# Expert layers' normalisation: rows loaded earlier, the prompt tile moved ahead of the last value remainder, and the scale and shift of four tiles moved to GpSimd

## The edit

In the expert layers the rows `ln_g` and `ln_b` go to the first 2048 columns of `wide` and are asked for in slice group 29, not after the last gathered row. In group 31 both last gathered rows are added before VectorE's last remainder, and tile 0's gate, residual, statistics and factors, as well as ScalarE's square root and normalisation of it, stand ahead of the last high part and the last remainder. GpSimd waits for that last remainder and then multiplies tiles 0 to 3 by `ln_g` and adds `ln_b`; VectorE does this for tile 4 alone. The norms that end the mixers (n of 0 and 2) keep the old division of the work.

```diff
-    rowsP = [ubuf[1], ubuf[2], gate_rows[:, 0, :], gate_rows[:, 1, :]]
+    rowsP = [wide[:, 0:D], wide[:, D:2 * D], gate_rows[:, 0, :], gate_rows[:, 1, :]]
...
 # VectorE
+            def norm_factors(n, i, gated):
+                part, evac, count = gated(i)
+                V.scalar_tensor_tensor(halves(x[:, i, :]), halves(x[:, i, :]), ALPHA, part, ALU.mult, ALU.add).then_inc(evac, 1)
+                ve.wait_ge(evac, count)
+                for c in range(2):
+                    do(V.bn_stats(stat[:, 2 * i + c, :], x[:, i, c * 512:(c + 1) * 512]))
+                settle()
+                V.bn_aggr(mv[:, i, :], stat[:, 2 * i:2 * i + 2, :]).then_inc(ln_stats, 1)
+                ve.wait_ge(dev_ready, 2 + n * NT + i + 1)
+                link(V.reciprocal(rstd[:, i:i + 1], rstd[:, i:i + 1]))
+                V.scalar_tensor_tensor(nmr[:, i:i + 1], mv[:, i, 0:1], -1.0, rstd[:, i:i + 1], ALU.mult, ALU.mult).then_inc(ln_factors, 1)
+
+            def norm_last(n, rows):
+                t = NT - 1
+                ve.wait_ge(ln_normed, n * NT + NT)
+                link(V.tensor_tensor(x[:, t, :], x[:, t, :], rows[0], ALU.mult))
+                ve.wait_ge(x_tile, (n + 1) * (NT - 1))
+                V.tensor_tensor(x[:, t, :], x[:, t, :], rows[1], ALU.add).then_inc(x_ready, 1)
+                ve.wait_ge(x_ready, n + 2)
...
-                    while added < (share + before) // 2:
+                    while added < (HK if hs == 31 else (share + before) // 2):
                         add_expert(added)
                         added += 1
+                    if hs == 31:
+                        ve.wait_ge(rows_loaded, 48 * (2 * l + 2))
+                        ve.wait_ge(acc_done, HK * (l + 1))
+                        norm_factors(2 * l + 1, 0, gated)
                     low(2 * hs + 1)
...
-                ve.wait_ge(acc_done, HK * (l + 1))
...
-                layer_norm(2 * l + 1, rowsP, gated)
+                for t in range(1, NT):
+                    norm_factors(2 * l + 1, t, gated)
+                norm_last(2 * l + 1, rowsP)
...
 # ScalarE
+                    if hs == 29:
+                        act.wait_ge(wf_ready, l * 32 + 30)
+                        load_norms(2 * l + 1, rowsP[0], rowsP[1])
+                    if hs == 31:
+                        normalise(2 * l + 1, 0)
                     high(NU_T + 2 * hs + 1)
...
-                act.wait_ge(acc_done, HK * (l + 1))
-                load_norms(2 * l + 1, rowsP[0], rowsP[1])
-                layer_norm(2 * l + 1)
+                for t in range(1, NT):
+                    normalise(2 * l + 1, t)
...
 # GpSimd
+            def scale_and_add(n, rows):
+                for t in range(NT - 1):
+                    pool.wait_ge(ln_normed, n * NT + t + 1)
+                    link(G.tensor_tensor(x[:, t, :], x[:, t, :], rows[0], ALU.mult))
                     G.tensor_tensor(x[:, t, :], x[:, t, :], rows[1], ALU.add).then_inc(x_tile, 1)
...
-                layer_norm(2 * l + 1, rowsP)
+                pool.wait_ge(lo_v, (l + 1) * NV_T)
+                scale_and_add(2 * l + 1, rowsP)
```

More of the change, by code:

```diff
@@ L1023, in modulated, with halves @@
                     last.then_inc(h_evac_v, 1)
+            def halves(z):
+                return z.rearrange("p (c d) -> p c d", c=2)
+            def norm_factors(n, i, gated):
[16 more added lines that the diff above has]
+                ve.wait_ge(x_ready, n + 2)
             def layer_norm(n, rows, gated):
@@ L1028, in layer_norm @@
                 settle()
[L1029 to L1053, removed]
+                for i in range(NT):
+                    norm_factors(n, i, gated)
+                    if i:
+                        ve.wait_ge(ln_normed, n * NT + i)
+                        V.tensor_tensor(x[:, i - 1, :], x[:, i - 1, :], rows[0], ALU.mult).then_inc(x_scaled, 1)
+                norm_last(n, rows)
             def even():
@@ L1419, in add_expert, with gated @@
                         V.scalar_tensor_tensor(acc0[:], ubuf[k % NGAT], A0[:, k:k + 1], acc0[:], ALU.mult, ALU.add).then_inc(acc_done, 1)
+                def gated(t):
+                    if t == 0:
+                        link(V.tensor_tensor(acc0[:], acc0[:], rowsP[2], ALU.mult))
+                        return acc0[:].rearrange("p (c d) -> p c d", c=2), t0_added, l + 1
+                    ve.wait_ge(products, at["vt", l, t - 1])
+                    part = PS[:, 2 * t - 2:2 * t, :]
+                    link(V.tensor_tensor(part, part, rowsP[3].rearrange("p (c d) -> p c d", c=2), ALU.mult))
+                    return part, v_evac, l * 4 + t
                 weigh(0)
@@ L1437, in peer @@
                         added += 1
-                ve.wait_ge(acc_done, HK * (l + 1))
-                def gated(t):
-                    if t == 0:
-                        link(V.tensor_tensor(acc0[:], acc0[:], rowsP[2], ALU.mult))
-                        return acc0[:].rearrange("p (c d) -> p c d", c=2), t0_added, l + 1
-                    ve.wait_ge(products, at["vt", l, t - 1])
-                    part = PS[:, 2 * t - 2:2 * t, :]
-                    link(V.tensor_tensor(part, part, rowsP[3].rearrange("p (c d) -> p c d", c=2), ALU.mult))
-                    return part, v_evac, l * 4 + t
-                layer_norm(2 * l + 1, rowsP, gated)
+                for t in range(1, NT):
+                    norm_factors(2 * l + 1, t, gated)
+                norm_last(2 * l + 1, rowsP)
             def odd():
@@ L1652, in load_gates, with normalise @@
                               gdram[n // 2, n % 2].rearrange("a d -> (a d)").partition_broadcast(P)).then_inc(rows_loaded, 16)
+            def normalise(n, t):
+                act.wait_ge(ln_stats, n * NT + t + 1)
+                S.activation(rstd[:, t:t + 1], mv[:, t, 1:2], ACT.Sqrt, bias=eps[:, 0:1]).then_inc(dev_ready, 1)
+                act.wait_ge(ln_factors, n * NT + t + 1)
+                S.activation(x[:, t, :], x[:, t, :], ACT.Identity, bias=nmr[:, t:t + 1], scale=rstd[:, t:t + 1]).then_inc(ln_normed, 1)
             def layer_norm(n):
                 for t in range(NT):
[L1657 to L1660, removed]
+                    normalise(n, t)
             def deviation(n_var, n):
@@ L2051, in layer_norm @@
                 for t in range(NT - 1):
-                    pool.wait_ge(x_scaled, n * (NT - 1) + t + 1)
+                    pool.wait_ge(x_scaled, n // 2 * (NT - 1) + t + 1)
+                    G.tensor_tensor(x[:, t, :], x[:, t, :], rows[1], ALU.add).then_inc(x_tile, 1)
+            def scale_and_add(n, rows):
+                for t in range(NT - 1):
+                    pool.wait_ge(ln_normed, n * NT + t + 1)
+                    link(G.tensor_tensor(x[:, t, :], x[:, t, :], rows[0], ALU.mult))
                     G.tensor_tensor(x[:, t, :], x[:, t, :], rows[1], ALU.add).then_inc(x_tile, 1)
```

## The program it belongs to

```python
def _layer_norm(x, g, b, eps=1e-5):
    xf = x.astype(jnp.float32)
    mu = xf.mean(-1, keepdims=True)
    var = jnp.square(xf - mu).mean(-1, keepdims=True)
    return ((xf - mu) * lax.rsqrt(var + eps) * g + b).astype(x.dtype)

def _peer(x, w_q, sub_keys, u_tab, v_tab):
    ...
        g = jax.nn.softmax(best, axis=-1)
        act = jax.nn.gelu(jnp.einsum('thkd,td->thk', u_tab[idx], xb).astype(jnp.float32), approximate=False)
        return jnp.einsum('thk,thkd->td', (g * act).astype(xb.dtype), v_tab[idx])
...
# in each layer: x <- LayerNorm(ALPHA * x + gate * peer(x * (1 + scale) + shift)) * ln2_g + ln2_b
```

## Where the time went without the edit

| | us |
|---|---|
| time, median of 3 runs (lowest to highest) | 5082.45 (5081.28 to 5086.05) |
| time of the profiled execution | 5082.14 |
| its span | 5080.4 |
| TensorE matmul busy | 4803.1 (95%) |
| VectorE busy | 3087.3 (61%) |
| ScalarE busy | 1501.2 (30%) |
| GpSimd busy | 1538.9 (30%) |

### Its profile

One profiled execution on the slowest core, in us unless ns is written; L12 is line 12 of the kernel. 1 busy time (PEld: TensorE's weight loads), 2 busy tenths in 40 slices (PEclk: granted clock), 3 DMA queues, 4 the chain that ended last, 5 costly groups with the idle time before them and its releaser, 6 DMA issues. The chain is left out here.

```text
span 5080.4 us, 62511 instructions
## 1 busy us (share of the span) xinstructions
PE 4803.1 (95%) x26019; PEld 4080.5 (80%) x26019; DVE 3087.3 (61%) x4731; ACT 1501.2 (30%) x1891; POOL 1538.9 (30%) x873
## 2 busy tenths in 40 slices
PE   5989879999999999999789899799999999999997
PEld 3767778888888888888678699788888888888886
DVE  2151569927888156666657742589368882466666
ACT  0120122224444322222334431212234443222222
POOL 0020222332222365553221200223322223555532
PEclk7989989999999999999889999899999999999999
DMA  7161022334555478888211121223345554688884
GB/s 315 59 235 36 22 83 88 120 125 145 174 174 174 178 266 308 299 303 297 95 42 55 42 80 51 75 75 125 125 141 174 174 174 175 243 312 302 295 293 147
DMA packets 281034, 838.00 MB, mean 165 GB/s; under 512 B 25078, under 2 KB 163574, under 8 KB 220334
## 3 DMA queue, kind: packets, MB, share of 16 engines
q1 hardware_dynamic: 67104, 520.91, 27.3%
q10 hardware_dynamic: 168592, 178.71, 10.7%
q0 software_dynamic: 45056, 134.38, 8.0%
HBM read 677.02 MB, written 156.82 MB: 164 GB/s over the span
## 5 line engine op out<-in xcount | busy, mean ns | idle before, releaser
L2114 POOL TENSOR_TENSOR wL<-raw,wH 128x2048 fp32r<-128x2048 f32 x144 | 668.2, 4641 | 1539.5 <-ACT wH L1820 1539.5
L651 PE MATMUL PS<-hH,wH 128*128 128x512 f32 (+1 forms) x2560 | 963.9, 377 | 27.3 <-POOL wL L2114 26.3
L652 PE MATMUL PS<-hL,wH 128*128 128x512 f32 (+1 forms) x2560 | 960.4, 375 | 0.0
L653 PE MATMUL PS<-hH,wL 128*128 128x512 f32 (+1 forms) x2560 | 958.9, 375 | 0.0
L1820 ACT ACTIVATE wH<-raw 128x2048 fp32r<-128x2048 f32 x272 | 520.6, 1915 | 1021.7 <-PE PS L653 1014.1
L653 PE MATMUL PS<-wH,WL 128*128 128x512 f32 x2048 | 800.7, 391 | 0.0
L1407 DVE TENSOR_TENSOR wL<-raw,wH 128x2048 fp32r<-128x2048 f32 x128 | 293.4, 2292 | 465.4 <-ACT wH L1820 465.4
L651 PEld LDWEIGHTS PS<-hH,wH 128*128 128x128 f32 x2560 | 483.9, 189 | 99.1 <-issue 27.0
L2134 POOL DMA_INDIRECT ubuf<-in_v,idxV x256 | 380.2, 1485 | 563.3 <-DVE acc L1419 517.9
L653 PEld LDWEIGHTS PS<-hH,wL 128*128 128x128 f32 x2560 | 482.9, 189 | 82.5
L652 PEld LDWEIGHTS PS<-hL,wH 128*128 128x128 f32 x2560 | 483.7, 189 | 69.1
(11 more groups left out here) (381 smaller groups left out, 8326.2 us busy)
## 6 DMA issues: line engine op xcount, KB each, us to landing
raw<-in_u SPq DMA_DIRECT2D x128, 1024.0 KB, 6.7
raw<-in_v SPq DMA_DIRECT2D x128, 1024.0 KB, 4.9
expert_acts<-abuf ACTq DMA_DIRECT2D x128, 512.0 KB, 3.2
expert_gates<-wide ACTq DMA_DIRECT2D x64, 1024.0 KB, 6.5
wide<-expert_acts SPq DMA_DIRECT2D x64, 1024.0 KB, 5.8
ring<-in_w_mod SPq DMA_DIRECT2D x48, 1024.0 KB, 9.4
wide<-expert_gates SPq DMA_DIRECT2D x16, 2048.0 KB, 11.2
gb<-expert_gates SPq DMA_DIRECT2D x16, 2048.0 KB, 12.0
```

The costliest lines, as they stand in the source:

```text
L651: nc.tensor.matmul(out, lhsH, rhsH, start=start, stop=False)
L652: nc.tensor.matmul(out, lhsH, rhsL, start=False, stop=False)
L653: return nc.tensor.matmul(out, lhsL, rhsH, start=False, stop=stop)
L2114: G.tensor_tensor(wL[:, n % NSPLIT, :], raw[:, n % NRAW, :], wH[:, n % NSPLIT, :].bitcast(f32), ALU.subtract).then_inc(lo_u, 1)
```

## A guess before measuring

TensorE is busy almost throughout, but VectorE's norm sets the end of both expert layers. 13.8 us earlier per layer, less three waits of about 1.6 and a little, leaves about 8, 16 in all: 5065 us, range 5052 to 5071.

## Measured

About level: a run takes 0.28% less time than it did.

| | before | after |
|---|---|---|
| median of 9 runs each (lowest to highest), us | 5084.73 (5080.31 to 5087.56) | 5069.3 (5064.97 to 5075.1) |
| profiled span, us | 5080.4 | 5067.0 |
| GpSimd busy, us | 1538.9 | 1554.7 |
| VectorE busy, us | 3087.3 | 3083.6 |

The ratio is 0.9972, with a 95% interval from 0.9963 to 0.998: 10 to 19 us faster, 14 by the ratio itself.

The account below looks back on a forecast made before the run.

Parts of the forecast that it names:

- rows asked for in time: End of each expert layer: VectorE's 5.45 us idle for the norm's rows ahead of tile 0 is put to use.
- Tile 0 ahead of the last remainder: Expert layer's end: tile 0's 4.7 us moves into VectorE's idle time; tile 1 starts 7.1 us earlier, near 5039.4.
- TensorE to lose 0.4 us: At the last remainder, ending near 5036.7: TensorE, with an estimated slack of 1.1 us, loses some 0.4 us.
- The scale and shift on GpSimd: Norm ending each expert layer: VectorE loses its multiplications of 1.14 us net each; GpSimd makes two passes per tile.
- hold up the next tile's factor instruction: Norm ending each expert layer: factor instruction waits for GpSimd's passes; three tiles lose about 1.6 us each; held the likelier.
- The sum: Per expert layer: end near 5060.8, 13.8 us earlier; with the waits about 8 us are left, 16 in all.
- a little at the end: End of each expert layer's norm: a small unsized loss beyond the three tiles' waits of about 1.6 us each.
- alternative without waits: Both expert layers: factor instructions do not wait for GpSimd; 27 us saved, 5055 us; held less likely, no separate chance.
- The other side: Expert layers' norms: GpSimd's passes hold up all VectorE work; tile 9.4 us, layer 1.5 us later, 5085; slower 0.03.

## Review

### Why the prediction was right, and which of its steps missed

**The main cause, rows asked for in time.** The prediction took VectorE's waiting for the rows of the norm (5.45 us in the second expert layer, 5.27 in the first) off the path. With this part alone the kernel took 5073.12 us against 5085.52 (ratio 0.9979), and in the trace the two layers end 5.22 and 5.41 us earlier. That is 10.6 of the 14.65 us that the whole change saves up to the ends of the two norms, and it is the main cause of the measured gain. It works because TensorE's product for tile 1 was final before VectorE asked for it (VectorE goes on to tile 1 without a wait), and VectorE set the end in both layers.

**Tile 0 ahead of the last remainder.** The prediction saw that this frees less than tile 0's own 4.7 us, since VectorE then has to wait for TensorE's product of tile 1: with the rows, tile 1 was to start 7.1 us earlier, and TensorE to lose 0.4 us. The wait is there (3.15 us), but the step was too high. Counted from the start of the last remainder but one, tile 1 starts 18.31 us later with the change and did so 24.72 us later before (5046.48 - 5021.76): 6.41 us earlier. By the same measure the last remainder ends 15.16 us later and did at 13.39, so it comes 1.77 us late where the prediction had about 1.5; and TensorE's last matmul starts at 31.48 us and did at 30.43, so TensorE is 1.05 us later, not 0.4. Its slack was some 0.7 us (1.77 - 1.05), not the estimated 1.1. Most of the 4.7 us thus became a wait for TensorE, and the tile's move is worth about 1 us per layer: with rows early and tile 0 ahead, but the old division of the work, the stretches are 46.38 us, against 47.4 with the rows alone.

**The scale and shift on GpSimd.** The prediction let VectorE lose its multiplications of 1.14 us each, and held it the likelier that GpSimd's passes would then hold up the next tile's factor instruction, three times about 1.6 us a layer. That is what happened: the instruction takes 1.73, 1.64 and 1.61 us instead of 0.16, 4.5 us more per layer, and each ends within 0.02 us of a GpSimd pass. In place of it VectorE lost three multiplications between tiles (3.4 us), and its last multiplication, which took 3.33 us beside a GpSimd pass, takes 1.22. Net, the move is worth 0.96 us per layer up to the end of the norm (45.42 against 46.38). The times of the whole kernel do not show it: the ratio is 0.9972 with the move and 0.9971 without. Without tile 0's move it even costs 0.6 to 0.9 us per layer up to the end of the norm, since then four tiles wait.

**What makes the instruction wait.** The factor instruction read two SBUF tensors. Written with one tensor input and the other as a per-partition scalar, and nothing else changed, it took 0.21 us in the midst of GpSimd's passes, and the kernel 5061.04 us (ratio to before 0.9957, where the change has 0.9972). The two kernels' intervals overlap (0.9944 to 0.9971 over 5 runs, and 0.9963 to 0.998); in the traces the two layers end 4.14 and 4.16 us earlier. VectorE instructions with one SBUF tensor ran at full speed beside GpSimd all along: the statistics, and the residual, which is the same kind of instruction as the factor but has its other input in PSUM. The Trainium skill's page "SBUF — State Buffer", section "Who interferes with whom", has this as a rule: a VectorE instruction with two SBUF inputs contends with a GpSimd instruction that reads SBUF. The same page of the Trainium skill, section "Summary: rules for kernel authors", adds that the one that issues second is blocked until the first finishes. The trace agrees: the factor instructions began later than the GpSimd passes and ended within 0.02 us of them, with one element per partition too.

**The sum.** The prediction put 8 us per layer, 16 in all; the traces show 7.23 and 7.42 us up to the ends of the norms. That it came so close is in part luck, as two errors cancel. It let tile 1 start near 5039.4 and counted from there four tiles of 4.7 us, 1.3 us for ScalarE and two passes of VectorE (1.2 us each). These add up to 5062.0, not to the 5060.8 it gave, so to 12.6 us earlier, not 13.8: the 13.8 come out as 7.1, four multiplications of 1.14 and 2.1 at the last one, but only three multiplications lie between tiles. On the other side it took off, beyond three waits of 1.6 us, about 1 us for "a little at the end", and no row shows a loss there: both last instructions take 1.22 us. Its own terms without the two errors give 12.6 - 4.8 = 7.8 us. Of that 0.7 us are missing because tile 1 started later, and the waits cost 4.5 us, not 4.8, which gives the 7.4 us measured.

Next, 5082.45 less 16 is 5066.4, 1 us above the 5065 that it named. The kernel before had a median of 5084.73 us when measured beside the change, 2.3 us above that start, which is over half of the 4 us between 5065 and 5069.3. The medians show a gain of 15.4 us, the ratio 14. The profiled program also ends 4.5 us after VectorE's last instruction instead of 5.8.

The prediction's alternative without waits (27 us, 5055) is ruled out by the factor instructions of 1.6 to 1.7 us. It was also too high by itself: the changed kernel whose factor instruction does not wait saves 22.95 us up to the ends of the norms and took 5061.04 us. The other side (all of VectorE held up by GpSimd's passes, 5085) is ruled out by the statistics, which took 1.29 us beside a pass as they did before.

**What stays open.** A stretch that no edit touches differs between profiles: from the end of layer 0's norm to the end of the next mixer's norm it took 708.0 to 708.9 us in the three kernels in which VectorE multiplies, and 710.9 to 711.3 in the three in which GpSimd does. The difference of some 2.4 us is as large as what the move to GpSimd gains in both norms. 56.7 us into that stretch the six profiles still agree within 0.03 us; they part where TensorE's granted clock, at half until then, returns to full (0.50 up to 2570 us and 0.86 in the next 10 us in the profile before). They part again around 300 us into it: behind a short pause of TensorE the granted clock was 0.96 from 300 to 305 us in the kernel before, but 0.50 in the same 5 us of the change and of the kernel with the rows alone. From 290 us on the change loses 2.2 us against the kernel before, but the one with the rows alone, where VectorE multiplies, loses 2.4 as well. So the late return of the clock there is not peculiar to the kernels with the move, and with one profile of each it can't be told whether the order of the norm's work has a hand in it; nor was it tried. The same goes for the 1.3 us behind VectorE's last instruction: the changed kernel with the one-input factor has GpSimd's passes too and ends 5.8 us after it.

### What to carry to other kernels

A load that sets the start of a serial tail should be asked for in any buffer that is free earlier; find it as idle time of the last engine that ends in "issue" or a DMA, and check in the rows that the next producer (here TensorE's products) is ready by then. Look also where the wait stands: in the kernel before, VectorE waited for the rows ahead of tile 0's gate (5041.79), and the first instruction that reads one of them starts 9.4 us later (5051.16). To wait only there might have been enough; it was not tried. Before work is moved from VectorE to GpSimd, list VectorE's instructions that will run beside it and have two SBUF tensor inputs, the tiny ones first: each can last until GpSimd's pass ends, and a [P, 1] operand passed as a per-partition scalar avoided it here. Work that fills an engine's idle gap is free only if every engine that it calls on (here ScalarE, with the last high part) had slack there as well.

### What the runs showed of the hardware

A VectorE instruction of 128x1 elements with two SBUF inputs lasted up to 2.09 us beside a GpSimd tensor_tensor (in layer 0 of the run without tile 0's move), against 0.16 us alone. The profile shows such a wait as duration of the instruction, not as idle time: from the busy time of VectorE alone (3083.6 us after, 3087.3 before) one would read that the move took almost nothing off it. GpSimd's passes of 128x1024 hardly changed: 2.34 to 2.35 us in the kernel before and 2.34 to 2.41 us with the change. With the rows alone, where GpSimd only adds and no factor instruction waits, the first pass took 2.41 us too, so the difference does not come from these waits.
